# Gate columns in the value projection, and gated outputs turned by DMA, in a hybrid decoder on eight cores

**Trace summary.** One profiled execution on the slowest core, in us unless ns is written; L12 is line 12 of the kernel. 1 busy time (PEld: TensorE's weight loads), 2 busy tenths in 40 slices (PEclk: granted clock), 3 DMA queues, 4 the chain that ended last, 5 costly groups with the idle time before them and its releaser, 6 DMA issues.

```text
span 595.1 us, 20157 instructions; the slowest of 8 cores (592.4 to 595.1 us)
## 1 busy us (share of the span) xinstructions
PE 573.3 (96%) x7432; PEld 462.1 (78%) x7468; DVE 428.4 (72%) x958; ACT 337.3 (57%) x683; POOL 214.5 (36%) x240
## 2 busy tenths in 40 slices
PE   6899999999999999999999999999999999999995
PEld 4446887766777667787777888888888888888885
DVE  3485687778777787766757977777777777777764
ACT  3586573886667866665665245444444444444442
POOL 1004401422333213331444345444454444444332
PEclk9799999999999999999999999999999999999999
DMA  8999904666677776335557730211121111211012
GB/s 226 335 327 271 182 5 142 187 205 178 162 214 233 180 221 173 139 108 107 121 99 153 166 143 37 74 70 63 65 72 71 63 70 63 76 66 66 31 65 72
DMA packets 26433, 78.85 MB, mean 132 GB/s; under 512 B 2977, under 2 KB 5665, under 8 KB 26338
## 3 DMA queue, kind: packets, MB, share of 16 engines
q1 hardware_dynamic: 18864, 66.60, 32.5%
q0 software_dynamic: 6784, 10.49, 12.5%
q10 hardware_dynamic: 690, 0.48, 0.3%
HBM read 61.30 MB, written 26.74 MB: 148 GB/s over the span
## 4 chain that ended last, share of the span: by engine, by line
PE 93%; DMA 2%; DVE 2%; issue 2%; ACT 1%; SPq 0%; DVEq 0%; ACTq 0%
PE ps L461 51%; PE ps L454 29%; DMA main<-w_gla 2%; PE ps L519 1%; PE ps L692 1%; PE ps L591 1%; PE ps L601 1%; PE ps L609 1%; PE ps L594 1%; PE ps L627 1%; PE ps L635 1%; PE ps L538 1%; PE ps L528 1%; PE ps L570 1%; PE ps L578 1%
## 5 line engine op out<-in xcount | busy, mean ns | idle before, releaser
L461 PE MATMUL ps<-main 128*128 128x128 bf16 x5440 | 319.2, 219 | 0.2
L461 PEld LDWEIGHTS ps<-main 128*128 128x128 bf16 x5440 | 309.5, 98 | 5.4 <-issue 0.8
L454 PE MATMUL ps<-main 128*128 128x512 bf16 x780 | 181.1, 380 | 7.9 <-issue 2.8
L454 PEld LDWEIGHTS ps<-main 128*128 128x128 bf16 x816 | 76.4, 98 | 88.5 <-issue 7.2
L1133 ACT ACT_TABLE_LOAD x16 | 20.5, 1283 | 119.0 <-DVE main L1509 119.0
L1772 POOL TENSOR_TENSOR main<-main 128x1024 bf16<-128x1024 f32 x13 | 30.9, 2375 | 150.8 <-ACT main L1030 146.4
L1799 POOL TENSOR_TENSOR main<-main 128x512 f32<-128x512 f32 x15 | 19.1, 1273 | 104.7 <-ACT main L1149 104.7
L1084 ACT ACTIVATE main<-ps 128x256 bf16<-128x256 f32 x64 | 23.6, 384 | 52.6 <-PE ps L594 52.6
L1794 POOL TENSOR_TENSOR main<-main 128x512 bf16<-128x512 f32 x33 | 42.1, 1280 | 10.6 <-DVE main L1558 4.3
L1762 POOL TENSOR_TENSOR main<-main 128x512 f32<-128x512 f32 x30 | 38.1, 1269 | 21.3 <-ACT main L1020 21.3
L1505 DVE BATCH_NORM_STATS2 main<-ps 128x6 f32<-128x512 f32 x34 | 23.6, 697 | 29.8 <-PE ps L454 29.8
(11 more groups left out here) (144 smaller groups left out, 763.7 us busy)
## 6 DMA issues: line engine op xcount, KB each, us to landing
main<-w_gla SPq DMA_DIRECT2D x24, 512.0 KB, 10.7
main<-x SPq DMA_DIRECT2D x17, 512.0 KB, 4.9
main<-st SPq DMA_DIRECT2D x16, 512.0 KB, 9.1
x_kept<-main SPq DMA_DIRECT2D x16, 512.0 KB, 8.3
sts<-main SPq DMA_DIRECT2D x16, 512.0 KB, 3.9
main<-w_cmlp POOLq DMA_DIRECT2D x32, 256.0 KB, 9.0
main<-x_kept SPq DMA_DIRECT2D x16, 512.0 KB, 4.0
y<-main SPq DMA_DIRECT2D x15, 512.0 KB, 2.8
```

The lines of the kernel that those rows point to most:

```text
L454: done = pe.matmul(ps[:, 0:512], lhsT=hT[:, kt, :], rhs=w3[:, kt, c0:c0 + 512], start=(kt == 0), stop=(kt == 7))
L461: done = pe.matmul(ps[:, col(r)], lhsT=w3[:, kt, c0 + r * 128:c0 + r * 128 + 128], rhs=hT[:, kt, :], start=(kt == 0), stop=(kt == 7))
```

**Timings so far.**

| what | value |
|---|---|
| time, median of three runs | 596.46 us |
| the profiled execution: span of its slowest core | 595.1 us (cores 592.4 to 595.1) |
| TensorE matmuls busy | 573.3 us, 96% |
| VectorE busy | 428.4 us, 72% |
| ScalarE busy | 337.3 us, 57% |
| 190 to 210 us: TensorE, VectorE, ScalarE busy, of 20 us | 19.84, 15.25, 13.03 us |
| the same stretch: granted clock, DMA share | 1.00, 0.67 |
| one step of the loop, by the start of the turns' weight loads at 181.55 and 199.93 us | 18.38 us |
| issue to landing of 512 KB: x loaded, state loaded, x kept, state stored | 4.9, 9.1, 8.3, 3.9 us |
| a step without sample state: keys times decay on VectorE, start and length | 264.32, 0.69 us |
| the same step: out projection's second half starts on TensorE | 266.15 us |

**Computes.**

```python
def gla_mixer(h, s0, w_in, w_a_up, b_a_up, g_onorm, w_out):
    proj = h @ w_in                      # 1024 -> q 512, k 512, v 1024, gate 1024, a_low 16
    q, k, v, gate, a_low = jnp.split(proj, [...], axis=-1)
    gate_logit = (a_low @ w_a_up + b_a_up).astype(jnp.float32)
    log_a = (jax.nn.log_sigmoid(gate_logit) / GLA_GATE_TAU).reshape(bsz, t, GLA_HEADS, GLA_DK)
    o, s_new = gla_chunked(q, k, v, log_a, s0, ...)
    o = rmsnorm(o, g_onorm).astype(h.dtype)
    o = o.reshape(bsz, t, GLA_VW) * jax.nn.silu(gate)
    return o @ w_out, s_new
```

**Modification.** The weights of the low-rank gate are copied as 16 columns ahead of the value columns. In tiles 5 to 16 the value projection is cut into 272, 512 and 256 columns instead of 512 and 512; the first cut holds the 16 gate columns, with tokens on the partitions. VectorE copies them out of PSUM, turns them in 32 by 32 blocks and spreads them with a mask (`rmask4`). The gated outputs of tiles 5 to 15 are turned by a DMA from `og` to `ogT`, issued by SyncE; VectorE then scales `ogT` in place, in tiles where it used to scale while it emptied PSUM. The lists of the engines are reordered as the diff shows. The table that names the PSUM banks changes with it.

```diff
@@ layout and tile ranges
+NFU = 5
+TD0, TD1 = 5, 16
-    w_in_A = pa.alloc([8, 3 * D], BF16)
+    w_in_A = pa.alloc([8, 3 * D + 16], BF16)
+    a_tok = pa.alloc([32], BF16)
+    a_turn = pa.alloc([32], BF16)
+    bmask4, rmask4 = cst[:, 384:388], cst[:, 388:392]
+    c[:, 388:392] = np.where(((s // 32) == np.arange(4)[None, :]) | (s == 16), 1.0, 0.0)
@@ TensorE
+        def project_cols(ps, hT, c0, n):
+
+            for kt in range(8):
+                done = pe.matmul(ps[:, 0:n], lhsT=hT[:, kt, :], rhs=w_in_A[:, kt, c0:c0 + n], start=(kt == 0), stop=(kt == 7))
+            return done
+
+        def gla_va(t):
+            ps = fresh(pe, "va", t)
...
+            wait_h(pe, t)
+            project_cols(ps, hT_buf(t), 1024, 272).then_inc(va_pe, 1)
+
+        def gla_vb(t):
+            ps = fresh(pe, "v", (t, 0))
+            project_cols(ps, hT_buf(t), 1296, 512).then_inc(v_pe[0], 1)
+
+        def gla_vc(t):
+            ps = fresh(pe, "vc", t)
+            project_cols(ps, hT_buf(t), 1808, 256).then_inc(v_pe[1], 1)
@@ TensorE's order
         for s in range(5, NT):
             gla_o(s - 1)
             gla_S(s - 1)
-            gla_alow(s)
-            gla_v(s, 0)
+            gla_va(s)
+            gla_vb(s)
             gla_gate_up(s)
-            gla_v(s, 1)
+            if s > 5:
+                gla_out(s - 2, 1)
+            gla_vc(s)
             if s == S1:
                 sample_o()
             gla_g(s, 0)
-            gla_ogT(s - 1)
-            gla_g(s, 1)
+            if s - 1 < TD0:
+                gla_ogT(s - 1)
             if S0 <= s < S1:
                 sample_state(2 * (s - S0))
             ones(s + 1)
@@
             gla_k(s)
             if S0 <= s < S1:
                 sample_state(2 * (s - S0) + 1)
-            gla_out(s - 1, 0)
+            gla_g(s, 1)
             gla_kT(s)
             gla_scores(s)
             if s == S1:
                 sample_out(0)
                 sample_out(1)
-            gla_out(s - 1, 1)
+            gla_out(s - 1, 0)
+        gla_out(NT - 2, 1)
@@ SyncE
+        def turn_og(t):
+            sp.wait_ge(og_dve, 4 * t)
+            sp.wait_ge(out_pe[0], t - 1)
+            sp.wait_ge(out_pe[1], t - 1)
+            sp.dma_start(out=ogT(t), in_=og[:, :], transpose=True).then_inc(ogT_dma, 16)
+
         for s in range(5, NT):
-            keep_x1(s - 2)
             u = 2 * (s - S0)
             if S0 < s < S1 and u - 1 + NSB < 16:
                 load_S(u - 1 + NSB)
+            if TD0 <= s - 1 < TD1:
+                turn_og(s - 1)
+            keep_x1(s - 2)
+            if S0 <= s < S1:
+                store_S(u)
+                store_S(u + 1)
             if s + 3 < NT:
                 load_x(s + 3)
             else:
                 load_x1(s + 4 - NT)
-            if S0 <= s < S1:
-                store_S(u)
-                store_S(u + 1)
-                if u + NSB < 16:
-                    load_S(u + NSB)
+            if S0 <= s < S1 and u + NSB < 16:
+                load_S(u + NSB)
@@ ScalarE's order
+            gla_va(s)
             gla_softplus(s)
-            gla_v(s, 0)
-            gla_v(s, 1)
-            norm_sq(s + 2)
+            gla_vb(s)
+            gla_vc(s)
...
             gla_enc(s)
+            norm_sq(s + 2)
             if S0 <= s < S1:
                 sample_cast(2 * (s - S0) + 1)
                 sample_oT(2 * (s - S0))
             norm_rs(s + 1)
+            if S0 <= s < S1:
+                sample_oT(2 * (s - S0) + 1)
             gla_gate(s, 0)
             gla_gate(s, 1)
             exp_table(s - 2)
-            if S0 <= s < S1:
-                sample_oT(2 * (s - S0) + 1)
@@ VectorE
+        def gla_alow_turned(t):
+            n = t - NFU + 1
+            dve.wait_ge(va_pe, n)
...
+            dve.tensor_copy(out=a_tok[:, 0:16], in_=banks[bk("va", t)][:, 0:16]).then_inc(atok_dve, 1)
+            dve.wait_ge(atok_dve, n)
+            dve.transpose(out=a_turn[:, :], in_=a_tok[:, :]).then_inc(aturn_dve, 1)
+            dve.wait_ge(aturn_dve, n)
+            dve.wait_ge(gu_pe, t - 1)
+            dve.tensor_tensor(out=aT[t % 2].rearrange("p (a b) -> p a b", a=4),
+                              in0=a_turn.unsqueeze(1).to_broadcast([128, 4, 32]),
+                              in1=rmask4.unsqueeze(2).to_broadcast([128, 4, 32]), op=ALU.mult).then_inc(alow_dve, 1)
+
+        def gla_ogT_scaled(t):
+            dve.wait_ge(ogT_dma, 16 * (t - TD0 + 1))
+            dve.tensor_tensor(out=ogT(t), in0=ogT(t), in1=GON8.unsqueeze(2).to_broadcast([128, 8, 128]),
+                              op=ALU.mult).then_inc(ogT_dve, 1)
@@ VectorE's order
         for s in range(5, NT):
-            gla_x1(3 if s == 5 else s - 2, 1)
-            gla_alow(s)
+            if s == 5:
+                gla_x1(3, 1)
+            gla_alow_turned(s)
             gla_P(s - 1)
             gla_og(s - 1)
             gla_scan(s)
+            if s > 5:
+                gla_x1(s - 2, 1)
             gla_Sbf(s - 1)
-            gla_ogT(s - 1)
+            if s - 1 < TD0:
+                gla_ogT(s - 1)
@@
             if S0 <= s < S1:
                 sample_state(2 * (s - S0) + 1)
+            if TD0 <= s - 1 < TD1:
+                gla_ogT_scaled(s - 1)
             gla_kN(s)
             gla_scT(s)
             gla_x1(s - 1, 0)
```

More of the change, by code:

```diff
@@ L30 @@
 A_CAST = ("dve", "dve", "act", "dve") + ("dve", "act", "dve", "dve") * 2 + ("dve", "act") * 5 + ("dve",) * 2
-BANKS = "0123456701235460127546301725463017542630175462013620371542610542637261705430261753246017624531072150"
+BANKS = "012345670123546012754630172546301754263017546201362037154261054263726170543026175324"
 class Carver:
@@ L172, in build @@
     mask_p, mask_s = cst[:, 128:256], cst[:, 256:384]
-    bmask4 = cst[:, 384:388]
+    bmask4, rmask4 = cst[:, 384:388], cst[:, 388:392]
     R8 = cst[:, 392:520]
@@ L274, in ogT, with ogT_turns @@
         return ogT_more[t - 2] if t in (2, 3) else ogT_main
+    def ogT_turns(t):
+        return t if t < TD0 else t - (TD1 - TD0)
     def one_tenant(t):
@@ L320, in build @@
     v_pe, v_act = [sem("v0_pe"), sem("v1_pe")], [sem("v0_act"), sem("v1_act")]
+    va_pe, va_act, atok_dve, aturn_dve = sem("va_pe"), sem("va_act"), sem("atok_dve"), sem("aturn_dve")
     g_pe, g_act = [sem("g0_pe"), sem("g1_pe")], [sem("g0_act"), sem("g1_act")]
@@ L326, in build @@
     rs4_act, og_dve, ogT_pe, ogT_dve = sem("rs4_act"), sem("og_dve"), sem("ogT_pe"), sem("ogT_dve")
+    ogT_dma = sem("ogT_dma")
     out_pe, x1_dve = [sem("out0_pe"), sem("out1_pe")], [sem("x10_dve"), sem("x11_dve")]
@@ L340, in build @@
     bank_of, holder, pe_clock, free_at = {}, [None] * 8, [0], [0] * 8
-    PE_NS = {"ws": 500, "wsum": 1000, "ones": 200, "alow": 150, "gu": 230, "v": 1730, "g": 1730, "q": 1790, "k": 1790,
+    PE_NS = {"va": 940, "vc": 880, "ws": 500, "wsum": 1000, "ones": 200, "alow": 150, "gu": 230, "v": 1730, "g": 1730, "q": 1790, "k": 1790,
              "kT": 230, "sc": 230, "o": 440, "S": 220, "ogT": 450, "out": 1790, "Ss": 220, "oTs": 300, "os": 440,
              "ogTs": 450, "outs": 1790, "vv": 1730, "gg": 1790, "u": 1790, "mix": 230, "y": 1790, "onesf": 200}
-    KEPT_NS = {"ws": 1500, "wsum": 16000, "ones": 1300, "alow": 600, "gu": 3000, "v": 2000, "g": 7000, "q": 1600, "k": 1600,
+    KEPT_NS = {"va": 2600, "vc": 2000, "ws": 1500, "wsum": 16000, "ones": 1300, "alow": 600, "gu": 3000, "v": 2000, "g": 7000, "q": 1600, "k": 1600,
                "kT": 900, "sc": 1500, "o": 5200, "S": 3500, "ogT": 1400, "out": 2600, "Ss": 3500, "oTs": 1500, "os": 6000,
@@ L363, in emptied @@
             "alow": lambda: (alow_dve, t + 1),
+            "va": lambda: (va_act, t - NFU + 1),
+            "vc": lambda: (v_act[1], t + 1),
             "gu": lambda: (sp_act, 2 * t + 1),
@@ L427, in wA_dst @@
         b, kp = wA_parts(i)
-        c0 = b * 512
+        c0 = b * 512 + (16 if b > 1 else 0)
         return w_in_A[:, 2 * kp:2 * kp + 2, c0:c0 + 512]
@@ L542, in gla_v @@
             ps = fresh(pe, "v", (t, j))
-            project(ps, hT_buf(t), w_in_A, 1024 + j * 512, 2 + j if t == 0 else None).then_inc(v_pe[j], 1)
+            project(ps, hT_buf(t), w_in_A, 1040 + j * 512, 2 + j if t == 0 else None).then_inc(v_pe[j], 1)
+        def project_cols(ps, hT, c0, n):
[4 more added lines that the diff above has]
+            ps = fresh(pe, "va", t)
+            if t == NFU:
+                pe.wait_ge(alow_cast, 2)
+            wait_h(pe, t)
[6 more added lines that the diff above has]
+            project_cols(ps, hT_buf(t), 1808, 256).then_inc(v_pe[1], 1)
         def gla_g(t, j):
             ps = fresh(pe, "g", (t, j))
-            project(ps, hT_buf(t), w_in_A, 2048 + j * 512, 4 + j if t == 0 else None).then_inc(g_pe[j], 1)
+            project(ps, hT_buf(t), w_in_A, 2064 + j * 512, 4 + j if t == 0 else None).then_inc(g_pe[j], 1)
         def gla_q(t):
@@ L586, in gla_o @@
             pe.wait_ge(v_act[1], t + 1)
+            if t >= NFU:
+                pe.wait_ge(va_act, t - NFU + 1)
```

(36 more changed lines are left out.)

**Outcome.** The kernel now needs 2.4% more time.

The changed kernel takes 611.5 us (611.14 to 612.37) where the kernel before takes 596.48 us: a ratio of 1.0244, with a 95% interval of 1.0231 to 1.0257. It is 15 us slower. Executions in which the chip was in its slower state are left out of every time given here.

The account below looks back on a forecast made before the run. The prediction took TensorE to bound the kernel: 8.5 us of work removed, less 7.5 and 0.5 us of waits for VectorE, leaves 0.5 us less, so 596.0 us, range 589.5 to 605.

Parts of the forecast that it names:

- 8.5 us of work off TensorE: TensorE sheds the gate projection, 0.3 us in 12 steps (3.5 us), and the turns, 0.45 us in 11 (5 us).
- The wait of the out projection for VectorE: Out projection stalls about 1.1 us for VectorE's scaling behind the sample state, tiles 6 to 12, 7.5 us in all.
- Without sample work VectorE is done almost in time, 0.1 us a step: In steps 13 to 16 VectorE's scaling is almost ready for the out projection, costing 0.1 us a step.
- The transfer was taken as in time: Turning transfer has some 8 us before the scaling, 6 to 7 without sample work; half a megabyte lands in 4 to 9.
- The gate's own chain: The gate's operations on VectorE take near 1 us and hide under the 512 value columns on TensorE.
- 7.5 + 0.5 us: Waits given back: 7.5 us of out projection stalls in tiles 6 to 12, 0.5 us in steps without sample work.

**Why the prediction was wrong.**

The main cause of the measured loss is one operation. The change turns the gated output by DMA, and VectorE then has to scale it in SBUF, where before it scaled while it emptied PSUM and TensorE did not wait. The new operation stands in VectorE's list behind the scaled keys and the second sample state, and the out projection waits for it ten times, 14.0 us in all. With that operation alone left out, and the norm gain with it, the changed kernel took 594.5 us instead of 611.5 us. The gate columns and the new order do not pay by themselves either: with the turns and their scaling put back as they were the kernel took 603.6 us, 1% more than the kernel before.

Point by point:

- The prediction took 8.5 us of work off TensorE (0.3 us a step for the gate projection, 0.45 us for the turns). The size of one step was right: with the scaling left out and another PSUM bank for the out projection a step took 17.67 us against 18.38 us, 0.71 us less. The sum was not reached: that kernel took 592.2 us, 4.7 us less than the kernel before; new waits came up in the first step of the loop (1.8 us for ScalarE) and in step 14 (0.6 us for the transfer).
- The wait of the out projection for VectorE was foreseen, with the right cause, but put at 1.1 us in seven steps. TensorE lost 1.49 us in six of them, since the scaling took 1.56 us there and not 1.22 us. The price came from a row in which the operation reads PSUM. Now both inputs are in SBUF, and it ended 1.08 us after the end of an addition of GpSimd that had begun before it. In the seventh (step 7) it began before the addition and took 1.22 us, and TensorE lost 1.14 us, near the 1.1 us of the forecast. The difference is 0.34 us a step, some 2 us in the six.
- "Without sample work VectorE is done almost in time, 0.1 us a step" is the step of the prediction that failed most: 0.5 us were forecast and TensorE waited 5.0 us in the last steps. In step 15 it waited 0.75 us, again behind a GpSimd addition (the scaling took 1.92 us). In step 16 it waited 2.1 us, since the norm of layer 1's first tile (2.15 us on VectorE) stands ahead of the scaling there; the order of VectorE's list shows that and I did not look. In step 14 it waited 2.15 us, with the transfer late.
- Clock. On the slowest core TensorE ran at half speed for a while after each of the two waits of 2.1 us and lost about 1.6 us more each time. The prediction had no term for it. Not every core lost this: after the same wait in step 16 five of eight did. In the run without the scaling the granted clock stayed at 1.00 in the stretches from 260 to 340 us.
- A term that was missing: the out half that now stands behind the gate matmuls got the PSUM bank from which VectorE was still adding the state, 0.35 us in each of ten steps, 3.5 us. Another bank for it took a step of the kernel without scaling from 18.02 to 17.67 us and the kernel from 594.5 to 592.2 us.
- The transfer was taken as in time. In ten of eleven steps VectorE did not wait for it, so that was nearly right; in step 14 it landed 8.6 us after its issue and VectorE waited 2.02 us on the slowest core. It has no room to spare: when the scaling was moved ahead of the keys, VectorE waited for the transfer in six steps (11.9 us). That kernel took 610.6 us, but not by the transfer alone: in each of the seven steps with sample work the scaling ended 1.07 to 1.09 us behind an operation of GpSimd.
- The gate's own chain, 0.95 us, hid under the value columns as forecast.

The sum by these terms, in the steps 6 to 12: 6 x (1.49 + 0.35 - 0.71) + (1.14 + 0.35 - 0.71) = 7.6 us, measured 7.6; the rest of the +15 us are the last steps with their long waits and the low clock. The forecast of 596 us had 7.5 + 0.5 us to pay for 8.5 us of gain. In the loop of the slowest core 14.0 us of waits for the scaling, about 3.2 us of low clock and 3.5 us of bank waits were paid, 20.7 us.

Neither of the two other places tried in VectorE's list saved it. From the end of TensorE's key projection VectorE has 5.1 us of work until the next scores are ready (keys, scaling, sample state, key copy, scores), TensorE 4.4 us; both are sums of rounded rows. With the scaling between the keys and the sample state the one step in which the scaling began before GpSimd's addition took 18.8 us, still above the 18.4 us of the kernel before, the others 19.8 us, and the kernel 609.0 us. No run moved GpSimd's operations out of the scaling's way, so what the change is worth without the collision is not shown.

**What to carry to other kernels.**

Moving a turn from TensorE to a DMA frees TensorE only if nobody has to touch the data behind the transfer: an operation that was free while PSUM was emptied becomes one more link between the transfer and the matmul, and it has to be placed and priced anew. Look for every place in the follower's list that the new link comes behind, the last step of the loop too, and compare that engine's whole work with TensorE's in the same stretch. A price from a row holds for its kinds of operands: two SBUF inputs beside a busy GpSimd are another case than one from PSUM.

**What the runs showed of the hardware.**

- The scaling of 128x1024 bf16 in SBUF took 1.22 us by itself, 1.56 and 1.92 us when a GpSimd addition was under way, 2.25 to 2.32 us when an addition of 512 columns (1.26 us) had just begun, and 2.88 us beside a multiplication of 1024 columns (2.35 us) that had. Where it came second it ended 1.07 to 1.09 us after GpSimd's operation. The addition of 512 columns, 1.26 us by itself, took 2.25 us when the scaling had begun first.
- A turning transfer of 128x1024 bf16 from SBUF to SBUF held SyncE's issue for 1.22 to 2.03 us and landed 3.0 to 8.6 us after it, median 5.2 us.
- Losses of 1.49 us at a time left TensorE's clock at 2.4 GHz. After waits of 2.1 us it ran at 1.2 GHz for a time on some cores and not on others: in step 16 of the changed kernel all eight cores waited 2.1 us, five had a mean granted clock of 0.91 in the stretch of 20 us around it and took 22.4 us for the step, three kept 1.00 and took 20.7 us.
